# Attention steps with q squares one exp later, and all q tiles ahead of the output tiles

### What does this kernel compute?

```python
def attention_mixer(h, w_in, w_out, q_gain, k_gain, cos, sin):
    proj = h @ w_in                                   # (B,S,1536)
    q, k, v = split(proj)                             # 8 q heads, 2 kv heads, d = 128
    q = apply_rope(rms_norm(q, q_gain), cos, sin) * d ** -0.5
    k = apply_rope(rms_norm(k, k_gain), cos, sin)
    for each block of queries:
        s = q_blk @ k.T                               # 2048 keys
        o_blk = softmax(s) @ v
    return o @ w_out
# h = h + attention; then u = rms_norm(h), h = h + relu(u @ w1)**2 @ w2
```

### What does the change do?

The list of spare units holds all 24 q units first and then all 24 output units, where before 8 output units stood between q unit 16 and q unit 17. The square of a q unit comes after the exp of the step behind the one in which the unit ends, one exp later. The 1/rms of q and output tiles moves from 4 to 6 steps behind, the scaling of output tiles from 6 to 8, the transposes of q tiles from 7 to 10, and those of output tiles from 8 to 10. No operation is added or taken away.

```diff
     q = [("q", c, hf) for c in range(Q_FIRST, 16) for hf in range(2)]
     o = [("o", c, hf) for c in range(12) for hf in range(2)]
-    return q[:16] + o[:8] + q[16:] + o[8:]
+    return q + o
...
                     e.activation(PT[:, n % 3, :], P2(2 * (n % 2)), AF.Exp, scale=128.0 ** -0.5).then_inc(a_exp, 1)
                     if n == 0:
                         kv_stat(s, 14)
-                    for i in units_at.get(n, ()):
+                    for i in units_at.get(n - 1, ()):
                         kind, c, hf = units[i]
                         if kind == "q":
                             q_square(s, c, hf, 2 * Q_FIRST + i)
                     for c in range(Q_FIRST, 16):
-                        if tile_step["q", c] + 4 == n:
+                        if tile_step["q", c] + 6 == n:
                             q_stat(s, c)
                     for c in range(12):
-                        if tile_step["o", c] + 4 == n:
+                        if tile_step["o", c] + 6 == n:
                             e.wait_ge(d_osq, 16 * s + c + 1)
                             rstd(ssn[:, c:c + 1], rsn[:, c:c + 1], 1.0 / D, a_rs)
                 for c in range(12):
-                    if tile_step["o", c] + 4 >= STEPS:
+                    if tile_step["o", c] + 6 >= STEPS:
...
                     for c in range(12):
-                        if tile_step["o", c] + 6 == n:
+                        if tile_step["o", c] + 8 == n:
                             scale_u(s, 2, c, G[:, GS[s][3], :])
...
                     for c in range(Q_FIRST, 16):
-                        if tile_step["q", c] + 7 == n:
+                        if tile_step["q", c] + 10 == n:
                             transpose_q(s, c)
                             if c + 2 < 16:
                                 table_q(s, c + 2)
                     for c in range(12):
-                        if tile_step["o", c] + 8 == n:
+                        if tile_step["o", c] + 10 == n:
                             transpose_u(s, 2, c)
```

More of the change, by code:

```diff
@@ L1267, in attention @@
                     for c in range(12):
-                        if tile_step["o", c] + 6 == n:
+                        if tile_step["o", c] + 8 == n:
                             scale_u(s, 2, c, G[:, GS[s][3], :])
                 for c in range(12):
-                    if tile_step["o", c] + 6 > STEPS:
+                    if tile_step["o", c] + 8 > STEPS:
                         scale_u(s, 2, c, G[:, GS[s][3], :])
@@ L1706, in attention @@
                     for c in range(12):
-                        if tile_step["o", c] + 8 == n:
+                        if tile_step["o", c] + 10 == n:
                             transpose_u(s, 2, c)
                 for c in range(12):
-                    if tile_step["o", c] + 8 > STEPS:
+                    if tile_step["o", c] + 10 > STEPS:
                         transpose_u(s, 2, c)
```

### What did one profiled run look like?

How to read it: one execution, slowest core, us unless ns; L and a number is a source line. 1 busy time by engine, 2 the same in 40 slices (tenths; PEclk the granted TensorE clock), 3 DMA queues, 4 the chain that set the end, 5 groups by cost and what they waited for, 6 DMA issues and landing times.

```text
span 3982.5 us, 59571 instructions; the slowest of 8 cores (3961.8 to 3982.5 us)
## 1 busy us (share of the span) xinstructions
PE 3736.3 (94%) x20480; PEld 1821.1 (46%) x20480; DVE 1596.0 (40%) x2366; ACT 1616.7 (41%) x2819; POOL 1012.6 (25%) x918
## 2 busy tenths in 40 slices
PE   7999999999977989999999999999999689999999
PEld 3444444444424555444444444444444255654444
DVE  5565543233342334322355565322224333342224
ACT  4554442123326876111335644331113378841113
POOL 2454432111232110211224454211111321111111
PEclk9999999999989999999999999999999799999999
DMA  8312279334442231412562212772223411313212
GB/s 180 67 36 42 46 146 187 62 73 103 71 89 42 38 55 32 76 30 43 80 150 46 43 38 55 149 130 43 43 43 62 85 36 36 55 33 64 43 22 85
DMA packets 411426, 275.13 MB, mean 69 GB/s; under 512 B 273792, under 2 KB 370304, under 8 KB 410624
## 3 DMA queue, kind: packets, MB, share of 16 engines
q0 software_dynamic: 96032, 111.16, 18.5%
q1 hardware_dynamic: 315104, 160.17, 17.1%
HBM read 275.46 MB, written 41.94 MB: 80 GB/s over the span
## 4 chain that ended last, share of the span: by engine, by line
PE 84%; DMA 5%; issue 3%; ACT 3%; DVE 3%; POOL 1%; SPq 1%; ACTq 0%; DVEq 0%; POOLq 0%
PE psall L297 79%; PE psall L296 5%; ACT sb_M L931 1%; DMA sb_M<-yg_scr 1%; DMA sb_uT<-sb_U 1%; DMA sb_M<-sb_M 1%; DMA at_scr<-sb_M 1%; DMA sb_C<-at_scr 1%; DMA sb_ring<-ret_w_in 1%; POOL sb_M L1414 1%; DVE sb_M L1030 0%; DVE sb_M L1020 0%; DVE sb_M L1019 0%; SPq L1538 0%; DVE sb_U L978 0%
## 5 line engine op out<-in xcount | busy, mean ns | idle before, releaser
L297 PE MATMUL psall<-sb_ring,sb_M 128*128 128x512 bf16 x5120 | 1118.3, 381 | 30.5 <-DMA sb_M<-yg_scr 23.5
L297 PE MATMUL psall<-sb_uT,sb_ring 128*128 128x512 bf16 x5120 | 1118.9, 379 | 8.8 <-ACT sb_M L718 7.3
L297 PE MATMUL psall<-sb_ring,sb_uT 128*128 128x512 bf16 x3328 | 834.5, 384 | 57.2 <-DVE sb_M L1223 43.9
L297 PEld LDWEIGHTS psall<-sb_ring,sb_M 128*128 128x128 bf16 x5120 | 502.3, 98 | 643.5 <-issue 46.6
L297 PEld LDWEIGHTS psall<-sb_uT,sb_ring 128*128 128x128 bf16 x5120 | 499.0, 98 | 609.7 <-issue 14.5
L848 ACT ACTIVATE sb_M<-psall 128x512 f32<-128x512 f32 x512 | 304.7, 597 | 1112.3 <-PE psall L297 1101.1
L1112 DVE TENSOR_TENSOR sb_M<-sb_M,psall 128x1024 f32<-128x1024 f32 x288 | 351.7, 1221 | 685.6 <-PE psall L297 685.6
L931 ACT ACTIVATE sb_M<-psall 128x1024 bf16<-128x1024 f32 x512 | 512.6, 1023 | 68.8 <-PE psall L297 52.4
L297 PEld LDWEIGHTS psall<-sb_ring,sb_uT 128*128 128x128 bf16 x3328 | 327.4, 99 | 462.1 <-issue 85.3
L1400 POOL TENSOR_TENSOR sb_M<-sb_M 128x512 bf16<-128x512 f32 x256 | 267.4, 1045 | 890.6 <-ACT sb_M L848 890.6
L1131 DVE TENSOR_TENSOR sb_M<-sb_M 128x512 bf16<-128x512 f32 x256 | 181.3, 708 | 639.7 <-ACT sb_M L848 639.6
(11 more groups left out here) (92 smaller groups left out, 2234.7 us busy)
## 6 DMA issues: line engine op xcount, KB each, us to landing
sb_ring<-mlp_w POOLq DMA_DIRECT2D x64, 1024.0 KB, 13.3
sb_M<-x SPq DMA_DIRECT2D x64, 512.0 KB, 5.2
sb_ring<-ret_w_in POOLq DMA_DIRECT2D x16, 1024.0 KB, 12.7
yg_scr<-sb_M SPq DMA_DIRECT2D x128, 128.0 KB, 1.8
y<-sb_M SPq DMA_DIRECT2D x32, 512.0 KB, 3.4
sb_ring<-ret_w_in POOLq DMA_DIRECT2D x16, 512.0 KB, 12.3
sb_ring<-ret_w_out POOLq DMA_DIRECT2D x8, 1024.0 KB, 9.2
sb_ring<-attn_w_in POOLq DMA_DIRECT2D x6, 1024.0 KB, 12.0
```

Source lines behind the costliest of these rows:

```text
L297: return e.matmul(out, w, x, start=start, stop=stop)
```

### How fast was the old version?

| | |
|---|---|
| time, median of 3 runs | 3987.46 us (3982.04 to 4487.88) |
| profiled execution: its time | 3984.38 us |
| its span, slowest core | 3982.5 us |
| spans of the 8 cores | 3961.8 to 3982.5 us |
| mean granted TensorE clock of the cores | 0.986 to 0.989 |
| TensorE busy (PE) | 3736.3 us, 94% |
| ScalarE busy (ACT) | 1616.7 us, 41% |
| VectorE busy (DVE) | 1596.0 us, 40% |
| GpSimd busy (POOL) | 1012.6 us, 25% |
| ScalarE, 512 exps of line 931 | 512.6 us, mean 1023 ns |
| chain that ended last | PE 84%, DMA 5%, issue 3%, ACT 3%, DVE 3% |

### What was expected?

The prediction took TensorE to set the pace in the softmax steps, ScalarE close behind. From 3987.46 us it took about 6.8 x 8 = 54 us, counted as 52 for small losses, giving 3935 us, range 3915 to 3965.

### Did it help?

Change in run time: -1.3%.

The changed kernel takes 0.9866 of the time before, 95% interval 0.9818 to 0.9914: 1.3% faster. Its four runs took 3927.68, 3934.78, 4108.5 and 4266.64 us, median 4021.64 us; the kernel before took 3982.04, 3987.46 and 4487.88 us and, in a fourth run beside the changed kernel, 4537.62 us. In the two longer runs of the changed kernel the cores of one die had a granted TensorE clock (1 is full speed) of 0.934 to 0.941 and of 0.891 to 0.898, those of the other die 0.985 to 0.988, and the ratios in this document leave such runs out.

The account below looks back on a forecast made before the run.

Parts of the forecast that it names:

- The main cause: In 128 q-work steps of each sequence, a square ahead of the next exp makes TensorE wait: 48 waits, 64.7 us.
- The sum: Softmax steps with q work: about 73 us lost, 9.2 per 32 steps; 2 to 2.5 stay, about 54 us saved.
- small losses elsewhere: Unnamed places in the kernel: they take the expected saving from about 54 us down to 52 us.
- The range: Whole kernel: 3935 us predicted, 3915 to 3965 us; within 2% of the time before 0.92.
- Order, not load: ScalarE in 32 steps with q work: its own work takes 35.9 us, under 38.7, so load is not the cause.
- All q tiles first: List of spare units, q ahead of output: moves the losses together and by itself removes none.
- Later statistics: 1/rms, scalings, transposes moved later: steps to spare before anything needs them; a statistic close behind some squares keeps some loss.
- The way to the other side: Later VectorE, GpSimd, DMA q chain holds up head outputs: 2 us at 32 boundaries, about 4060 us; over 2% slower 0.02.

### Why the gain came as forecast, and where the range missed

**The main cause.** Moving the square of a q unit behind one more exp makes the kernel faster: with this edit alone it took 0.9857 of the time (interval 0.9833 to 0.9880), and with everything but this edit 0.9999 (0.9987 to 1.0011). Before, ScalarE, which works in order, stood at the square until the unit's matmuls in the same step were through, and the exp that TensorE wanted next stood behind it. That cost 48 waits of 64.7 us in all; after the change they are 9.1 us, and the span is 56.8 us shorter. The forecast held that one exp later the exp that TensorE wants next is already done when the square waits. The trace after the change shows it: such an exp runs from 1245.60 to 1246.62 us, the square starts after 0.24 us of idle time at 1246.86, and TensorE starts the next scores at 1247.06 without a wait.

**The sum.** The forecast said that about 73 us were lost to q work, 9.2 us in each of eight stretches of 32 steps, that 2 to 2.5 us of each 9.2 would stay, and that 52 us would be saved. Measured, 32 steps went from 47.86 to 40.75 us. Without q work they take 38.68 us, four times the 9.67 us of eight steps, so 2.07 us stayed; 8 x 7.11 us make 56.9 us, and the span fell by 56.8. The forecast's sum left 2.4 us of each 9.2, which was 0.33 us too much, and the 2 us put aside for small losses elsewhere were not needed. The forecast ratio, 3935 / 3987.46 = 0.9869, stands beside a measured 0.9866. The mechanism was right, but agreement this close is in part luck: the spans of the eight cores of one execution differ by 18 to 21 us, and the interval of the ratio is about 19 us wide to either side.

**The range.** The forecast started from 3987.46 us for the kernel before, subtracted the saving, and gave 3915 to 3965 us. The median of the changed kernel's four runs is 4021.64 us, 56.64 us above that. The failed step is a term that the sum put at nothing without a reason: the time by which some runs of one and the same kernel are longer than the others. One of the three times that it started from, 4487.88 us, already was 500 us above the other two, and the range answered only for the size of the saving. In its place the runs showed 3927.68, 3934.78, 4108.5 and 4266.64 us: two of four were 174 and 332 us above 3934.78, about three and six times the saving, and they put the median 90 us above the mean of the other two. The kernel before had 4487.88 and 4537.62 us in four runs, so the change did not bring this; why those runs are longer no run here shows. What the change does is told by the ratio, 0.9866 (0.9818 to 0.9914).

**Order, not load.** The forecast held that ScalarE's own work fits: 35.9 us in 32 steps of 38.7. It did. With the squares two exps later the same work ran at 39.33 us for 32 steps, and ScalarE was as busy after the change (1617.4 us) as before (1616.7). The Trainium skill, in "Perfetto Trace Analysis", section "Optimization Strategy", says to find the gaps on the engine that one optimizes, to see which semaphore they wait for, and to make those dependencies "start sooner, or complete faster". This trace agrees for "start sooner": exp and square take as long as before (1023 and 596 ns), and only the gaps went.

**All q tiles first.** The forecast said that this removes nothing by itself. With the order alone changed the ratio was 0.9998 (0.9985 to 1.0012), and 48 waits of 63.4 us remained.

**Later statistics.** The forecast said that the later statistics, scalings and transposes have steps to spare before anything needs them, and it named, without a size, a statistic close behind some squares among the losses that stay. Both came so: no new wait of TensorE appeared, and six steps behind, the statistic of every third q tile stands directly behind the square of a later unit. In the trace after the change square and statistic run together from 1279.02 us, the exp starts only at 1280.04, and TensorE waits 0.56 us for it:

```profile
1279.02 0.60 ACT L904 ACTIVATE sb_M<-psall 128x512 bf16<-128x512 f32 x1 [0.94 <-PE psall L297]
...
1279.51 0.29 ACT L700 ACTIVATE sb_st<-sb_st 128x8 f32<-128x8 f32 x1
...
1279.90 0.21 ACT L702 ACTIVATE sb_st<-sb_st 128x8 f32<-128x8 f32 x1
...
1280.04 2.93 ACT L931 ACTIVATE sb_M<-psall 128x1024 bf16<-128x1024 f32 x3
...
1281.21 0.59 PE L297 MATMUL psall<-sb_uT,sb_M 128*128 128x512 bf16 x2 [0.56 <-ACT sb_M L931]
```

The kernel before had such a pair too (square at 1262.47 us, statistic at 1262.96 us, and behind them its longest wait, 1.9 us). With the q statistic of the changed kernel alone back at four steps the pair is gone, 32 steps took 40.03 us instead of 40.75, and the waits fell from 9.1 to 1.9 us. So the statistic did not need the two steps more, and they gave back about 0.72 x 8 = 5.8 us by the pace; the ratio of that kernel, 0.9853 (0.9810 to 0.9895), overlaps that of the whole change, so in the time itself this is not shown. The pair is not the whole of what stayed: with the squares two exps later a square and a statistic also run together, at 1256.79 us, but ScalarE does not idle before them; TensorE waits 0.38 us there, and 32 steps take 39.33 us. A kernel with the squares two exps later and no such pair was not run.

**The way to the other side.** The forecast feared that the later q chain would hold up the head outputs by 2 us at 32 boundaries of each sequence, 128 us in all. Nothing like it came: TensorE's list of waits after the change has no new entry, and the entry that grew most grew by 1.7 us.

### What carries over to other kernels?

On an engine that works in order, ask of each side job what the engine will wait for there, and what stands behind it: six squares of 0.49 us, each ahead of the exp that TensorE wanted next, cost 9.2 us in 32 steps; with the squares alone moved one exp later 1.35 us of that were left. Add up the engine's own work for the stretch first; where it fits, as 35.9 us in 38.7 did here, the loss is one of order and can be won back by moving a job, without making anything faster. After moving, look at which jobs now stand side by side behind idle time of the engine (a square and a statistic there cost 0.72 us in 32 steps), and leave in place what nothing waits for. Judge the change by a range that allows for the spread of single runs, or forecast the ratio.

### What did the runs show of the hardware?

- ScalarE starts the next operation before the record of the last one ends: exps of 1.02 us follow each other 0.98 us apart, and an exp starts 0.49 us after a square of 0.60 us. Sums of ScalarE's work are made from starts, not from durations.
- The list of TensorE's waits shows less than the pace does. With the square alone moved it has 2.3 us, while 32 steps take 40.03 - 38.68 = 1.35 us more than without q units, 10.8 us in eight stretches. After the whole change TensorE is busy for 39.57 us of 40.76, more than the 38.68 us that four times eight steps without q units take; with the squares two exps later the same matmuls are busy for 38.95 us of 39.33. So short hold-ups lie inside its busy time.
- A statistic's Ln and Exp between two large exps take 0.53 us from start to start (1291.06 to 1291.59 us before the change). The Trainium skill, in "ScalarE: Activation LUTs", section "Table sets: the hidden batching unit", says that one table set holds both exp and ln; the trace agrees, as it has a single table load, of 1.3 us, in the whole execution, ahead of the first exp.
